# Reading and updating the decode SSM state in one loop over the groups

## What was changed

The second loop goes away, and its update is done in the first loop, group by group: after the two matmuls that read a state, four matmuls of 128 columns form the product of x and the masked B for the same two sequences, and the state that lies in `St32` is scaled, added to and stored. The states are loaded once, not twice. The loads of the first two groups are issued ahead of the loop, and the load of group g+2 is issued behind the store of group g, into the same buffer. `Stb` gets a second buffer, and `Bm` moves to the place of `BTz`. The masked B and the decay are made ahead of the loop. The removed lines after the last `else:` are the second loop, shown above.

```diff
@@ -1082,6 +1082,7 @@
         xcT = self.av(o, [128, 5, 1152], BF16); o += 11520
+        o_btz = o
         BTz = self.av(o, [128, 2, 1152], BF16); o += 4608
...
@@ -1112,10 +1113,10 @@
         ctmp = [self.av(o_tile + i * 4096, [128, 1024], F32) for i in range(2)]
         oo = o_xp
         St32 = [self.av(oo + i * 2048, [128, 512], F32) for i in range(2)]; oo += 4096
-        Stb = self.av(oo, [128, 2, 4, 128], BF16); oo += 2048
+        Stb = [self.av(oo + i * 2048, [128, 2, 4, 128], BF16) for i in range(2)]; oo += 4096
         SbdT = [self.av(oo + i * 2048, [128, 2, 512], BF16) for i in range(2)]; oo += 4096
-        Bm = self.av(oo, [128, 2, 16, 64], BF16); oo += 4096
         assert oo <= o_xp + 12324 + 2112
+        Bm = self.av(o_btz, [128, 2, 16, 64], BF16)
 
@@ -1306,31 +1307,63 @@
             if not is_s:
                 c.op("pe", lambda e, cs=cs: e.matmul(yi[:, :], lhsT=xcT[:, 4, cs], rhs=st["ssd_b"][:, :], start=True, stop=True), reads=[t_xc[5][gi], st["t_ssd"]], writes=[self.pst[3]])
             else:
-                c.release(t_XP + t_XS + [t_rows])
+                c.release(t_XP + t_XS + [t_rows] + t_xc[4])
                 t_st = c.new_tok()
+                t_bm = c.new_tok()
                 t_S32 = [c.new_tok(), c.new_tok()]
+                t_Stb = [c.new_tok(), c.new_tok()]
                 t_Sbd = [c.new_tok(), c.new_tok()]
-                alltoks.extend([t_st] + t_S32 + t_Sbd)
-                c.op("dve", lambda e, cs=cs: e.tensor_tensor(CTm[:, :, :], xcT[:, 4, cs].unsqueeze(1).to_broadcast([128, 16, 128]), self.cb("smbt").rearrange("p (b t) -> p b t", b=16), ALU.mult),
-                     reads=[t_xc[5][gi], self.CT], writes=[t_st])
-                c.op("pool", lambda e: e.memset(Stb[:, :, :, :], 0.0), writes=[t_st])
-                for grp in range(8):
+                alltoks.extend([t_st, t_bm] + t_S32 + t_Stb + t_Sbd)
+
+                def st_in(grp):
                     s2 = grp % 2
                     c.dma("sp", St32[s2].rearrange("p (b a n) -> p b a n", b=2, a=4), d["st_ssm"].ap()[l][2 * grp:2 * grp + 2].rearrange("b (a hh) p n -> (hh p) b a n", hh=2),
                           writes=[t_S32[s2]], key="st%d" % s2)
+
+                st_in(0)
+                st_in(1)
+                c.op("dve", lambda e, cs=cs: e.tensor_tensor(CTm[:, :, :], xcT[:, 4, cs].unsqueeze(1).to_broadcast([128, 16, 128]), self.cb("smbt").rearrange("p (b t) -> p b t", b=16), ALU.mult),
+                     reads=[t_xc[5][gi], self.CT], writes=[t_st])
+                for i2 in range(2):
+                    c.op("pool", lambda e, i2=i2: e.memset(Stb[i2][:, :, :, :], 0.0), writes=[t_Stb[i2]])
+                for g in range(2):
+                    btk = xtok[:, sl, 512 + g * 128 + g * 64:512 + g * 128 + g * 64 + 64]
+                    c.op("dve", lambda e, g=g, btk=btk: e.tensor_tensor(Bm[:, g, :, :], btk.unsqueeze(1).to_broadcast([128, 16, 64]), self.cb("smtok").unsqueeze(2).to_broadcast([128, 16, 64]), ALU.mult),
+                         reads=[t_xtok[sl], self.CT], writes=[t_bm])
+                psx = self.psb(7)
+                c.op("dve", lambda e: e.tensor_copy(ysq[:, :].rearrange("p (h q) -> p h q", h=8), adt[:, 8, :].unsqueeze(2).to_broadcast([128, 8, 64])), reads=[t_dt, t_ysq], writes=[t_ysq])
+                for a in range(4):
+                    c.op("pe", lambda e, a=a: e.matmul(psx[:, a * 16:(a + 1) * 16], lhsT=ysq[:, a * 128:(a + 1) * 128], rhs=self.cf("smtok"), start=True, stop=True),
+                         reads=[t_ysq, self.CT, t_MT[sl]], writes=[self.pst[7]])
+                c.op("act", lambda e: e.activation(cdx[:, :, :].rearrange("p a b -> p (a b)"), psx[:, 0:64], AF.Exp), reads=[self.pst[7]], writes=[t_dt])
+                for grp in range(8):
+                    s2 = grp % 2
                     s4 = St32[s2].rearrange("p (b a n) -> p b a n", b=2, a=4)
-                    c.op("dve", lambda e, s4=s4: e.tensor_copy(Stb[:, :, 0:2, 0:64], s4[:, :, 0:2, :]), reads=[t_S32[s2], t_st], writes=[t_st])
-                    c.op("dve", lambda e, s4=s4: e.tensor_copy(Stb[:, :, 2:4, 64:128], s4[:, :, 2:4, :]), reads=[t_S32[s2], t_st], writes=[t_st])
+                    c.op("dve", lambda e, s4=s4, s2=s2: e.tensor_copy(Stb[s2][:, :, 0:2, 0:64], s4[:, :, 0:2, :]), reads=[t_S32[s2]], writes=[t_Stb[s2]])
+                    c.op("dve", lambda e, s4=s4, s2=s2: e.tensor_copy(Stb[s2][:, :, 2:4, 64:128], s4[:, :, 2:4, :]), reads=[t_S32[s2]], writes=[t_Stb[s2]])
                     tp2 = self.psb(2, BF16)
                     for bb in range(2):
                         for a in range(4):
-                            c.op("pe", lambda e, bb=bb, a=a, tp2=tp2: e.transpose(tp2[:, (bb * 4 + a) * 128:(bb * 4 + a + 1) * 128], Stb[:, bb, a, :], self.cb("ident")),
-                                 reads=[t_st, self.CT], writes=[self.pst[2]])
+                            c.op("pe", lambda e, bb=bb, a=a, tp2=tp2, s2=s2: e.transpose(tp2[:, (bb * 4 + a) * 128:(bb * 4 + a + 1) * 128], Stb[s2][:, bb, a, :], self.cb("ident")),
+                                 reads=[t_Stb[s2], self.CT], writes=[self.pst[2]])
                     c.op("act", lambda e, s2=s2, tp2=tp2: e.copy(SbdT[s2][:, :, :].rearrange("p b n -> p (b n)"), tp2), reads=[self.pst[2]], writes=[t_Sbd[s2]])
                     for bb in range(2):
-                        b = grp * 2 + bb
-                        c.op("pe", lambda e, b=b, bb=bb, s2=s2: e.matmul(yi[:, :], lhsT=CTm[:, b, :], rhs=SbdT[s2][:, bb, :], start=(b == 0), stop=(b == 15)),
+                        bq = grp * 2 + bb
+                        c.op("pe", lambda e, bq=bq, bb=bb, s2=s2: e.matmul(yi[:, :], lhsT=CTm[:, bq, :], rhs=SbdT[s2][:, bb, :], start=(bq == 0), stop=(bq == 15)),
                              reads=[t_st, t_Sbd[s2]], writes=[self.pst[3]])
+                    bank = 4 + s2
+                    pu = self.psb(bank)
+                    for a in range(4):
+                        g = a // 2
+                        c.op("pe", lambda e, a=a, g=g, pu=pu, grp=grp: e.matmul(pu[:, a * 128:(a + 1) * 128], lhsT=xdtt[:, sl, a * 128:(a + 1) * 128],
+                                                                                rhs=Bm[:, g, 2 * grp:2 * grp + 2, :].rearrange("p b n -> p (b n)"), start=True, stop=True),
+                             reads=[t_xd[sl], t_bm, t_L], writes=[self.pst[bank]])
+                    cdv = cdx[:, :, 2 * grp:2 * grp + 2].rearrange("p a b -> p b a").unsqueeze(3).to_broadcast([128, 2, 4, 64])
+                    c.op("dve", lambda e, s4=s4, cdv=cdv: e.tensor_tensor(s4, s4, cdv, ALU.mult), reads=[t_S32[s2], t_dt, t_Stb[s2]], writes=[t_S32[s2]])
+                    c.op("dve", lambda e, s4=s4, pu=pu: e.tensor_tensor(s4, s4, pu[:, :].rearrange("p (a b n) -> p b a n", a=4, b=2), ALU.add), reads=[t_S32[s2], self.pst[bank]], writes=[t_S32[s2]])
+                    c.dma("sp", self.o["ssm_s"].ap()[l][2 * grp:2 * grp + 2].rearrange("b (a hh) p n -> (hh p) b a n", hh=2), s4, reads=[t_S32[s2]], key="so%d" % s2)
+                    if grp + 2 < 8:
+                        st_in(grp + 2)
...
-            else:
...

```

## What the kernel has to compute

```python
D_MODEL = 1024; BATCH = 8; SEQ = 2048; DEPTH = 2; DEC_BATCH = 128; DEC_SEQ = 8
SSD_HEADS = 8; SSD_HEAD_DIM = 64; SSD_GROUPS = 2; SSD_STATE = 64; SSD_CHUNK = 128
...
def layer(h, p, conv_buf, ssm0, gla0, k_buf, v_buf, ...):
    u = rmsnorm(h, norm_w)
    proj = u @ w_in
    (z, xbc, dt, gq, gk, gv, gg, glr, sq, sk, sv, sg) = jnp.split(proj, _split_points(), axis=-1)
    xbc_c, conv_new = causal_conv(xbc, conv_buf, conv_w, conv_b)
    xs, bm, cm = jnp.split(xbc_c, [SSD_WIDTH, SSD_WIDTH + SSD_GROUPS * SSD_STATE], axis=-1)
    dtv = jax.nn.softplus(dt.astype(f32) + dt_bias.astype(f32))
    a = -jnp.exp(a_log.astype(f32))
    y, ssm_new = ssd_scan(xs, dtv, a, bm, cm, ssm0)
    y = y + d_skip.astype(f32)[:, None] * xs
    y = (y.reshape(Bsz, L, SSD_WIDTH) * jax.nn.silu(z.astype(f32)))
    y_ssd = rmsnorm(y.reshape(Bsz, L, SSD_GROUPS, -1), ssd_norm_w)
    ...                               # y_gla: gated linear attention; y_swa: sliding window attention
    h = h + jnp.concatenate([y_ssd, y_gla, y_swa], axis=-1) @ w_out
    h = h + jax.nn.sigmoid(h @ w_pg) * (p @ w_pe)
    return (h, ssm_new, conv_new, gla_new, k_new, v_new)

# in ssd_scan: state before each chunk, read with C and decayed, then updated with B and x
    ...
    y_inter = jnp.einsum('bctgn,bcgrpn->bctgrp', cm, s_prev) * jnp.exp(acum)[..., None]
    y = (y_intra + y_inter).reshape(Bsz, L, SSD_HEADS, P)
    return y, s_final.reshape(Bsz, SSD_HEADS, P, N)

# reference(): per layer, the prompt with zero states, the sample with its states
    hs, b1, b2, b3, b4, b5 = layer(hs, p_sample[i], state_conv[i], state_ssm[i], state_gla[i], ...)
```

## The kernel as it stood

| | |
|---|---|
| time, median of 3 runs | 2555.1 us (2547.57 to 2592.71) |
| profiled execution, time | 2551.4 us |
| profiled execution, span of the slowest core | 2549.9 us (cores: 2520.4 to 2549.9) |
| busy: PE, PEld, DVE, ACT, POOL | 1339.7, 659.8, 851.5, 725.2, 308.7 us |
| chain that ended last, by engine | PE 42%, DVE 21%, DMA 13%, ACT 10%, issue 9% |
| of it, loads of `st_ssm` (2 passes) | 2% |
| loads of `st_ssm` | 32 of 256 KB, 3.4 us median to landing |
| stores of `ssm_s` | 16 of 256 KB, 2.9 us median to landing |

### Its profile

One profiled execution on the slowest core, in us unless ns is written; L12 is line 12 of the kernel. 1 busy time (PEld: TensorE's weight loads), 2 busy tenths in 40 slices (PEclk: granted clock), 3 DMA queues, 4 the chain that ended last, 5 costly groups with the idle time before them and its releaser, 6 DMA issues.

```text
span 2549.9 us, 23594 instructions; the slowest of 8 cores (2520.4 to 2549.9 us)
## 1 busy us (share of the span) xinstructions
PE 1339.7 (53%) x7090; PEld 659.8 (26%) x7090; DVE 851.5 (33%) x1425; ACT 725.2 (28%) x1505; POOL 308.7 (12%) x329
## 2 busy tenths in 40 slices
PE   0455446496447356735553716526756436264178
PEld 0233222132233122322331302203323213021034
DVE  1242443223342542214335154322243350543212
ACT  0232243233223433213231233202322312432032
POOL 0000003221000131300100003201301000031003
PEclk9987575598767557757775855557878658555579
DMA  3204010321310104232220020135223101101241
GB/s 68 73 1 71 1 2 1 49 43 25 55 17 0 2 1 75 66 116 17 67 48 1 10 5 1 28 70 88 34 34 77 21 9 2 5 1 36 65 84 75
DMA packets 167981, 91.97 MB, mean 36 GB/s; under 512 B 130631, under 2 KB 153004, under 8 KB 167794
## 3 DMA queue, kind: packets, MB, share of 16 engines
q0 software_dynamic: 42992, 48.31, 12.2%
q1 hardware_dynamic: 124866, 42.16, 8.4%
HBM read 122.51 MB, written 20.18 MB: 56 GB/s over the span
## 4 chain that ended last, share of the span: by engine, by line
PE 42%; DVE 21%; DMA 13%; ACT 10%; issue 9%; POOL 2%; DVEq 1%; SPq 0%; ACTq 0%; POOLq 0%
PE ps L146 39%; DVE arena L1202 3%; DMA W<-w_out 3%; DMA arena<-st_ssm 2%; DVE arena L1296 2%; DMA arena<-st_conv 1%; DMA arena<-x_tok 1%; ACT arena L1387 1%; DMA W<-w_in 1%; DVE uT L588 1%; ACT arena L578 1%; POOL hT L1470 1%; DVE arena L1004 1%; DMA y_tok<-arena 1%; DVE arena L1391 1%
## 5 line engine op out<-in xcount | busy, mean ns | idle before, releaser
L146 PE MATMUL ps<-arena 128*128 128x64 bf16 (+5 forms) x910 | 144.5, 294 | 360.6 <-DVE arena L1296 121.3
L146 PE MATMUL ps<-uT,W 128*128 128x512 bf16 (+2 forms) x1360 | 281.8, 369 | 64.1 <-DMA W<-w_in 27.1
L146 PE MATMUL ps<-W,uT 128*128 128x512 bf16 (+3 forms) x1632 | 247.7, 307 | 36.0 <-ACT arena L742 19.5
L146 PEld LDWEIGHTS ps<-uT,W 128*128 128x128 bf16 (+1 forms) x1360 | 127.4, 102 | 217.1 <-issue 104.3
L146 PEld LDWEIGHTS ps<-arena 128*128 128x128 bf16 (+1 forms) x910 | 68.4, 130 | 433.6 <-issue 431.6
L146 PEld LDWEIGHTS ps<-W,uT 128*128 128x128 bf16 x1632 | 142.3, 99 | 142.8 <-issue 62.7
L146 PE MATMUL ps<-arena,cstb_sb 128*128 128x512 bf16 (+1 forms) x250 | 121.3, 598 | 75.4 <-ACT arena L578 46.4
L146 PE MATMUL ps<-arena,W 128*128 128x512 bf16 (+1 forms) x640 | 137.9, 360 | 0.0
L1434 DVE TENSOR_TENSOR hT<-hT,ps 128x512 f32<-128x512 f32 (+1 forms) x80 | 47.2, 607 | 168.9 <-PE ps L146 166.9
L146 PE MATMUL ps<-arena,cstf_sb 128*128 128x128 f32 (+3 forms) x98 | 37.7, 501 | 124.9 <-ACT arena L1064 51.3
L1470 POOL TENSOR_TENSOR hT<-hT,arena 128x512 f32<-128x512 f32 (+1 forms) x80 | 87.6, 1103 | 110.4 <-DVE arena L1469 109.9
(11 more groups left out here) (231 smaller groups left out, 2143.7 us busy)
## 6 DMA issues: line engine op xcount, KB each, us to landing
W<-w_in POOLq DMA_DIRECT2D x8, 1536.0 KB, 13.7
arena<-x_tok SPq DMA_DIRECT2D x17, 512.0 KB, 3.7
y_tok<-arena SPq DMA_DIRECT2D x17, 512.0 KB, 2.7
W<-w_out POOLq DMA_DIRECT2D x4, 2048.0 KB, 18.0
W<-w_pg POOLq DMA_DIRECT2D x4, 2048.0 KB, 17.2
arena<-st_ssm SPq DMA_DIRECT2D x32, 256.0 KB, 3.4
W<-w_in POOLq DMA_DIRECT2D x4, 1824.0 KB, 13.8
W<-w_in POOLq DMA_DIRECT2D x4, 1040.0 KB, 8.1
```

The costliest lines, as they stand in the source:

```text
L146: return self._e.matmul(*a, **k)
```

## On the chip

Faster: a run takes 2.9% less time than it did.

The changed kernel took 2482.1 us (median of 9 runs), beside 2557.7 us for the kernel before. The ratio is 0.971, with an interval of 0.968 to 0.974: 2.9% faster. The medians contain some runs in which one die or both ran more slowly; the ratio leaves those out. In the profiled execution the slowest core's span is 2485.2 us (2549.9 before), and the mean span of the eight cores fell from 2535.2 to 2468.7 us, by 66.5 us.

A forecast was written before the change was run, and what follows sets the result against it. No engine is full; the decode tile's chain of small steps and transfers bounds it. Per layer, 47 us of groups plus some 3 of preparation replace 83, saving 66 us in all from about 2553: 2487 us predicted, range 2468 to 2516.

The forecast's parts named there:

- the sum: Decode tile, per layer: eight groups are 2 x 5.6 + 3 x 12.0 = 47 us; with preparation about 50 for 83.
- 33 us go per layer: Decode tile: about 50 us instead of 83 us in each of two layers, 66 us in all.
- preparation ahead of the loop: Preparing the update moves ahead of the remaining loop and costs some 3 us; the 5.5 us between the loops go.
- a group at 5.6 us: Remaining loop: 4.3 us of reading, 0.5 of new matmuls, 0.7 of addition and 0.1 of hops.
- the way of a buffer through store and load: Remaining loop, two state buffers: store 2.9 us, load 3.2 to 3.4, hops 0.2; about 6.4 us between uses.
- 12.0: Two groups of the remaining loop, in us: 5.6 + 6.4, transfers mostly hidden only in alternate groups.
- 36.0: The 3 x 12.0 us in the eight groups of a layer's remaining loop.
- 0.8 us a round: Remaining loop: what the 6.4 us of store, load and hops cost beyond the other buffer's 5.6 us.

## Review

### Why the prediction was right

**The main cause.** The change made the kernel 2.9% faster because a serial loop went from the path. In each of the two layers the kernel before spent 43.3 us on updating the decode states after it had read them. A step was 5.61 us: the issue of a store, a load of 3.4 us, and two VectorE operations of 0.7 us, one after the other, because SyncE issued them in program order, the next load behind the store, which waited for the addition. After the change the same operations run inside the reading loop, where they add about a microsecond a group, and the loads run while the other buffer is worked on. From the masked C, where the tile's work on the states begins, to the first operation behind its loops it is 52.2 us instead of 85.9 in layer 1 and 51.2 instead of 85.2 in layer 0, while VectorE's work in that stretch stays at 20 us. In layer 1, of the 48.7 us that the second loop and its preparation took, 15.0 came back: 2.8 us of preparation ahead of the loop and 12.2 us in the loop, 3.7 of them waits for loads. What follows starts as much earlier and takes as long as before, 136.2 and 136.1 us to the end of the program.

**It takes both halves.** The change merges the loops and issues the loads two groups ahead. Each was tried without the other; ratios to the kernel before:

| | load behind the store of the step before | loads two ahead |
|---|---|---|
| two loops | 1 (the kernel before) | 0.990 |
| one loop | 0.9945 | 0.971 (the change) |

Alone they give 1.0% and 0.55%, together 2.9%. One loop with late loads takes away the 43 us of the second loop but then puts 3.4 us of load into each of the groups, which the reading loop of before had hidden; VectorE waited 29.2 us a layer for loads there, and 3.7 us in the changed kernel. Two loops with early loads still have nothing beside the transfers but 1.5 us of VectorE work a step: 32 us for a loop, not 43.

**The terms of the sum.** The prediction was 2487 us (2468 to 2516); 2482 were measured. It said that 33 us go per layer; the traces show 33.7 and 34.0. Its preparation ahead of the loop, "some 3 us", was 2.8: from the masked C to the first transposes it was 4.03 us before and 6.83 after. It put a group at 5.6 us; in a variant with three buffers for the state, where nothing but work is left in the chain, it was 5.24 to 5.30 in all groups but one, and 4.27 in the reading loop of before, so the update costs 1.0 us a group and not 1.3. It put the way of a buffer through store and load at 6.4 us; in the first of the three rounds in which a buffer comes round again and VectorE has to wait for it, it was 5.57 (end of an addition at 2308.04 to the next copy at 2313.61), for the store took 2.57 and the load 2.79 us, less than the 2.9 and 3.2 to 3.4 us read from the loop of before, where a store and a load were under way together. Two groups so were 10.97 us (additions at 2307.34 and 2318.31) and then 10.91, not 12.0. In the last round a slow store and load made them 13.98 us. The three rounds came to 35.9 us where the sum has 36.0: that they agree so closely is luck, for the two errors cancel. The Trainium skill ("DMA: Bandwidth & Descriptors", section "Anatomy of one DMA — SWDGE (gpsimd) path") fits a transfer that GpSimd issues as a fixed 2.0 us and the bytes at 436 GB/s; by it 256 KB are an estimated 2.6 us. The trace agrees in the first two rounds for the stores, which SyncE issues (2.57 and 2.59 us), and the loads were 0.1 to 0.2 us longer (2.79 and 2.71).

**What was only half seen.** The prediction said that the other buffer's group hides most of the transfers in alternate groups, so that the 6.4 us were to cost 0.8 us a round. The mechanism is the one in the trace, but in the first round the group that runs meanwhile (5.24 us from one addition to the next) and the transfers (5.57 us) are a near tie: VectorE waits 0.34 us. The chain of waits then names the transfers, as what ended last, and lists 5.4 us of them a round. A third buffer took all of them out of the chain, and the stretch of layer 1 became 3.8 us shorter, 3.0 us of it in the last round, where one load took 4.91 us; the kernel's ratio stayed at 0.971.

**What the cause is not.** Loading every state twice in the changed kernel left it at a ratio of 0.974, and one buffer for the packed state instead of two at 0.972. TensorE's granted clock was 0.50, the 1.2 GHz level, in the stretch before and after. So neither the halved bytes nor the second packing buffer carries the gain, and the clock in that stretch did not change.

**What stays open.** The ratio puts the fall at about 74 us (0.029 of 2555), with an interval of 67 to 81 us. Over the eight cores of the two profiled executions the stretches lost 68.3 us on average and the mean span 66.5, since the tile of layer 0 began 2.4 us later after the change. The stretches explain what these executions show; whether the ratio holds some us more is not settled.

### What to carry to other kernels

Price a loop by its step, not by its engines: where a step was a load, two short operations and the issue of a store in program order, it cost their sum, and the same work inside a loop that was waiting for something else cost about a quarter of it (12.2 us for 43.3). Merging two loops can lose what one of them had hidden; here four fifths of the gain were gone until the loads moved ahead in the same change. Where a chain names a transfer, look at what else was about to end at that time: the wait is worth only the difference.

### What was not expected of the hardware

The later transfers of a layer were longer. In the changed kernel's decode tile of layer 1 the third state load that the chain shows took 4.91 us where the two before it took 2.79 and 2.71, and in layer 0 it took 4.30. The trace shows that the store ahead of it took 3.46 us instead of 2.57, so that the load was issued later, at 2333.50, and the other buffer's store, at 2335.43, fell into it. That they delay each other was not tried by itself.

A VectorE multiplication of 128x1024 bf16 (the first half of the masked B) took 2.04 us after the change and 1.24 us before. In the changed kernel it starts at 2297.99 us, while GpSimd is in a multiplication of its own (2297.53 to 2298.93); in the kernel before GpSimd did nothing at that time. GpSimd's work does not lengthen every VectorE operation: the masked C ran just ahead, while GpSimd cleared the packing buffers (2295.73 to 2297.57), and was as short as in the kernel before (1.22 us by its record in both). With only one packing buffer to clear, GpSimd's multiplication began during the masked C, which kept its 1.22 us, and took 1.93 us itself; alone, in the kernel before, it took 1.09 us. That the two multiplications hold each other up fits these times, but no run moved one of them away.
